# Forget gates in four column groups of TensorE, and the decay of four heads spread by four row groups

### Which function is being tuned?

```python
zf = (h @ w_in)[..., ZF:]                                    # 4 columns, one for each forgetting head
logf = jax.nn.log_sigmoid((zf + b_forget).astype(jnp.float32)).transpose(0, 2, 1)
c = jnp.cumsum(logf, axis=-1)                                # (B, 4, S)
s = q @ k.T * (hd ** -0.5)
s = s + c[:, :, :, None] - c[:, :, None, :]
s = jnp.where(kpos[None, :] <= qpos[:, None], s, -jnp.inf)
o = jax.nn.softmax(s, axis=-1) @ v
```

### Which lines change?

`forget_gates` took 16 products per layer with 128 tokens stationary and 4 columns moving. It now takes 8, with 32 columns of the parameter tile stationary (of which the first 4 are the weights that are wanted) and all 256 tokens moving, each into one of four 32-row strips of PSUM. VectorE copies the strips, and `add_forget_parts` sums them and turns the result by two products with a selection matrix `fsel`. `sum_decay` moves behind the first part of the values of pair 0, and takes its gate columns 32 rows apart from a zeroed tile `decay_apart`, so that head f's sums come out at row 32f. `spread_decay` then takes each head's row group of 32 rows, each into a PSUM bank of its own.

```diff
+        fsel = sb("fsel", [P, N_FOX])
...
-        cum_by_head = work[0:N_FOX, 2048:3072].rearrange("p (f s) -> p f s", f=N_FOX)
+        forget_parts = work[:, 5120:5376]
+        cum_by_head = work[:, 2048:2048 + SEQ]
+        decay_apart = work[:, 3072:3072 + TB * P].rearrange("p (t g c) -> p t g c", t=TB, g=N_FOX)
...
+        spread = [bank[:, 0:SEQ] for bank in (lo[:, 2, :], lo[:, 3, :], acc[:, 0, :], acc[:, 2, :])]
...
             def forget_gates(l):
+
                 pe.wait_ge(small_full, l * SMALL + SMALL)
+                for k in range(KB):
+                    q = slice(T * (k % 4), T * (k % 4 + 1))
+                    mm = nc.tensor.matmul(acc[q, 0, 0:SEQ], params[:, k * N_FOX:k * N_FOX + T], actT[:, k, :],
+                                          start=(k < 4), stop=(k >= 4), skip_group_check=True)
+                mm.then_inc(forget_parts_done, 1)
+
+            def add_forget_parts(l):
+
+                pe.wait_ge(forget_parts_copied, l + 1)
                 for t in range(TB):
-                    for k in range(KB):
-                        mm = nc.tensor.matmul(acc[:, 0, t * N_FOX:(t + 1) * N_FOX], actT[:, k, t * P:(t + 1) * P],
-                                              wf[:, k, :], start=(t == 0 and k == 0), stop=(k == KB - 1),
-                                              skip_group_check=True)
+                    mm = nc.tensor.matmul(acc[:, 0, SEQ + t * N_FOX:SEQ + (t + 1) * N_FOX],
+                                          forget_parts[:, t * P:(t + 1) * P], fsel[:], start=(t == 0), stop=True,
+                                          skip_group_check=True)
                 mm.then_inc(forget_z, 1)
...
-                nc.tensor.matmul(acc[0:N_FOX, 0, P:P + SEQ], fg[:, 5, 0, :], tri0, start=False, stop=False,
+                apart = [decay_apart[:, t].rearrange("p g c -> p (g c)") for t in range(TB)]
+                nc.tensor.matmul(acc[:, 0, P:P + SEQ], apart[0], tri0, start=False, stop=False,
                                  skip_group_check=True)
-                nc.tensor.matmul(acc[0:N_FOX, 0, 2 * P:P + SEQ], fg[:, 5, 1, :], tri0[:, 0:P], start=False,
+                nc.tensor.matmul(acc[:, 0, 2 * P:P + SEQ], apart[1], tri0[:, 0:P], start=False,
                                  stop=True, skip_group_check=True)
...
                 pe.wait_ge(cum_read, l + 1)
                 for f in range(N_FOX):
-                    mm = nc.tensor.matmul(lo[:, 2 + f // 2, (f % 2) * SEQ:(f % 2 + 1) * SEQ],
-                                          ones[0:N_FOX, :], cum_by_head[:, f, :], start=(f % 2 == 0), stop=True,
+                    rows = slice(f * T, (f + 1) * T)
+                    mm = nc.tensor.matmul(spread[f], ones[rows, :], cum_by_head[rows, :], start=True, stop=True,
                                           skip_group_check=True)
                 mm.then_inc(spread_done, 1)
...
+                    if p == 0:
+                        add_forget_parts(l)
                     queries_keys(l, p, second_half, fulls)
-                    if p == 0:
-                        pe.wait_ge(const_full, 16 * CONST_LOADS)
-                        sum_decay(l)
                     if p >= 2:
                         weigh_values(l, p - 2, ring_free[QK_SLOT[p]])
                     if p < 6:
                         release = {0: ring_free[QK_SLOT[0]], 1: ring_free[QK_SLOT[1]]}.get(p)
                         values(l, 1 + p // 2, (first_half, second_half)[p % 2], fulls, release)
+                    if p == 0:
+                        pe.wait_ge(const_full, 16 * CONST_LOADS)
+                        sum_decay(l)
...
+            v.wait_ge(ident_full, 16)
+            nc.vector.tensor_reduce(fsel[:], ident.rearrange("p (g c) -> p c g", g=4)[:, 0:N_FOX, :], AX.X, ALU.add)
...
+                v.wait_ge(forget_parts_done, l + 1)
+                nc.vector.tensor_copy(forget_parts, acc[:, 0, 0:SEQ]).then_inc(forget_parts_copied, 1)
                 v.wait_ge(forget_z, l + 1)
...
-                nc.vector.tensor_scalar(fg[:, 5], fg[:, 6], INV_SCALE, None, ALU.mult).then_inc(decay_ready, 1)
+                nc.vector.memset(decay_apart, 0.0)
+                step(nc.vector.tensor_scalar(fg[:, 5], fg[:, 6], INV_SCALE, None, ALU.mult))
+                nc.vector.tensor_copy(decay_apart[:, :, :, 0], fg[:, 5]).then_inc(decay_ready, 1)
...
-                nc.vector.tensor_tensor(cum_by_head, acc[0:N_FOX, 0, P:P + SEQ].unsqueeze(1).to_broadcast(
-                    [N_FOX, N_FOX, SEQ]), ident[0:N_FOX, 0:N_FOX].unsqueeze(2).to_broadcast([N_FOX, N_FOX, SEQ]),
-                    ALU.mult).then_inc(cum_read, 1)
+                nc.vector.tensor_copy(cum_by_head, acc[:, 0, P:P + SEQ]).then_inc(cum_read, 1)
```

More of the change, by code:

```diff
@@ L266, in build @@
         actT_dve = sem("actT_dve")
+        forget_parts_done = sem("forget_parts_done")
+        forget_parts_copied = sem("forget_parts_copied")
         forget_z = sem("forget_z")
@@ L1100, in _ @@
         def _(v):
-            DVE_STEPS = 108
+            DVE_STEPS = 109
             steps = [0]
@@ L1256, in _ @@
                 start = v.value_load(start_i[0:1, bass.ds(l, 1)], min_val=0, max_val=MOST * DEPTH)
+                v.wait_ge(forget_parts_done, l + 1)
+                nc.vector.tensor_copy(forget_parts, acc[:, 0, 0:SEQ]).then_inc(forget_parts_copied, 1)
                 v.wait_ge(forget_z, l + 1)
-                step(nc.vector.tensor_tensor(fg[:, 0], acc[:, 0, 0:TB * N_FOX].rearrange("p (t n) -> p t n", t=TB),
+                step(nc.vector.tensor_tensor(fg[:, 0], acc[:, 0, SEQ:SEQ + TB * N_FOX].rearrange("p (t n) -> p t n", t=TB),
                                              bf.to_broadcast([P, TB, N_FOX]), ALU.add))
@@ L1283, in _ @@
                         for f in range(N_FOX):
-                            at = (f % 2) * SEQ
-                            nc.vector.tensor_tensor(fox_bias[:, f, 0:P], lo[:, 2 + f // 2, at:at + P],
+                            nc.vector.tensor_tensor(fox_bias[:, f, 0:P], spread[f][:, 0:P],
                                                     cst[:, C_MFOX:C_MFOX + P], ALU.add)
-                            op = nc.vector.tensor_tensor(fox_bias[:, f, P:SKEYS], lo[:, 2 + f // 2, at:at + SEQ],
+                            op = nc.vector.tensor_tensor(fox_bias[:, f, P:SKEYS], spread[f],
                                                          cst[:, C_MFOX + P:C_MFOX + SKEYS], ALU.add)
```

### What did one profiled run look like?

The page is one execution under the profiler, slowest core; times in us unless marked ns, Lnnn a source line. Parts: engine busy times, 40 slices in busy tenths (PEclk is TensorE's granted clock), DMA queues, the critical chain, the costliest instruction groups (busy, mean ns, idle before and its releaser), DMA issues.

```text
span 1279.0 us, 17811 instructions
## 1 busy us (share of the span) xinstructions
PE 1088.4 (85%) x6296; PEld 583.8 (46%) x6297; DVE 349.0 (27%) x841; ACT 186.3 (15%) x376; POOL 4.6 (0%) x13
## 2 busy tenths in 40 slices
PE   7999978999976679678899998899999876776685
PEld 5676544444433333334567654445454333333242
DVE  0764551111111111112366454112012111111113
ACT  2233311000010000001323331001001000010000
POOL 0000000000000000000000000000000000000000
PEclk9999989999998889889899999999999988888888
DMA  9914399999999999999951435549999999999995
GB/s 375 397 64 156 127 425 415 422 422 428 427 427 430 427 429 427 429 398 423 419 202 66 163 126 239 221 175 392 428 380 429 428 427 429 427 429 426 429 404 219
DMA packets 37031, 444.63 MB, mean 348 GB/s; under 512 B 4352, under 2 KB 4608, under 8 KB 6144
## 3 DMA queue, kind: packets, MB, share of 16 engines
q1 hardware_dynamic: 35840, 439.91, 82.4%
q0 software_dynamic: 1152, 4.19, 0.8%
HBM read 443.04 MB, written 1.05 MB: 347 GB/s over the span
## 4 chain that ended last, share of the span: by engine, by line
PE 58%; DMA 36%; issue 3%; DVE 2%; DVEq 0%; ACT 0%; SPq 0%
DMA ring<-in_w_down_dram 36%; PE lo L613 12%; PE lo L625 10%; PE acc L524 9%; PE lo L600 5%; PE acc L502 5%; PE lo L725 3%; PE acc L588 3%; PE acc L686 2%; PE lo L588 1%; PE acc L566 1%; PE lo L554 1%; PE lo L543 1%; PE acc L792 1%; PE lo L541 1%
## 5 line engine op out<-in xcount | busy, mean ns | idle before, releaser
L625 PE MATMUL lo<-ring,work 128*32 128x512 f32 x2096 | 262.4, 642 | 135.8 <-DMA ring<-in_w_down_dram 112.6
L625 PEld LDWEIGHTS lo<-ring,work 128*32 128x32 f32 x2096 | 95.7, 115 | 280.5 <-DMA ring<-in_w_down_dram 128.1
L600 PEld LDWEIGHTS lo<-work,h 128*128 128x128 f32 x1152 | 149.8, 207 | 82.0 <-issue 78.3
L613 PE MATMUL lo<-ring,work 128*64 128x512 f32 x800 | 177.4, 599 | 9.5 <-DMA ring<-in_w_down_dram 3.6
L600 PE MATMUL lo<-work,h 128*128 128x128 f32 x1152 | 168.3, 299 | 14.3 <-issue 12.5
L524 PE MATMUL acc<-ring 128*128 128x256 f32 x512 | 119.2, 388 | 0.0
L613 PEld LDWEIGHTS lo<-ring,work 128*64 128x64 f32 x800 | 58.0, 138 | 123.8 <-issue 118.4
L524 PEld LDWEIGHTS acc<-ring 128*128 128x128 f32 x512 | 98.3, 195 | 20.1 <-issue 7.4
L1075 ACT ACTIVATE work<-lo 64x512 f32<-64x512 f32 x24 | 14.3, 594 | 485.8 <-PE lo L625 485.8
L1439 DVE COPY work<-lo 128x512 f32<-128x512 f32 x24 | 16.6, 692 | 213.1 <-PE lo L625 213.1
L1236 DVE COPY work<-lo 128x512 f32<-128x512 f32 x68 | 47.0, 692 | 75.8 <-PE lo L600 75.6
(11 more groups left out here) (195 smaller groups left out, 708.1 us busy)
## 6 DMA issues: line engine op xcount, KB each, us to landing
ring<-in_w_gate_dram SPq DMA_DIRECT2D x64, 2048.0 KB, 17.5
ring<-in_w_up_dram SPq DMA_DIRECT2D x64, 2048.0 KB, 24.7
ring<-in_w_down_dram SPq DMA_DIRECT2D x48, 2048.0 KB, 23.6
ring<-in_w_in_dram SPq DMA_DIRECT2D x24, 1024.0 KB, 26.2
work<-in_w_down_dram SPq DMA_DIRECT2D x16, 1024.0 KB, 25.7
ln_gb<-in_w_down_dram SPq DMA_DIRECT2D x16, 1024.0 KB, 27.6
ring<-in_w_out_dram SPq DMA_DIRECT2D x8, 1024.0 KB, 28.7
ln_gb<-in_ln_dram POOLq DMA_DIRECT2D x8, 512.0 KB, 11.6
```

The costliest lines, as they stand in the source:

```text
L600: mm = nc.tensor.matmul(lo[:, 2 + k // 4, (k % 4) * P:(k % 4 + 1) * P], h[:, t, k * P:(k + 1) * P], place_t[:, t], start=(k % 4 == 0 and t ...
L613: mm = nc.tensor.matmul(lo[half * W:(half + 1) * W, bank, :], lhsT, slot[:, at:at + 512], start=start, stop=stop, skip_group_check=True)
L625: return nc.tensor.matmul(lo[at * T:(at + 1) * T, bank, :], lhsT, slot[:, col:col + 512], start=start, stop=stop, skip_group_check=True)
```

### How fast was the old version?

| what | value |
|---|---|
| median of 3 runs | 1279.87 us (1277.7 to 1282.17) |
| profiled execution, its own time | 1280.67 us |
| its span | 1279.0 us |
| mean granted TensorE clock | 0.935 |
| TensorE products busy | 1088.4 us (85% of the span) |
| VectorE busy | 349.0 us (27%) |
| ScalarE busy | 186.3 us (15%) |
| DMA | 444.63 MB, mean 348 GB/s |
| chain that ended last | PE 58%, DMA 36%, issue 3%, DVE 2% |

### What was expected?

The prediction took TensorE alone to bound the kernel where the change acts. Savings of 3.3 us per layer, 6.6 in all, plus half of one clock dip, led to 1272.5 us, range 1268 to 1277.5.

### Did it help?

Faster: a run takes 0.81% less time than it did.

The changed kernel took 1267.28 us (median of 4 runs, 1266.94 to 1267.52). The kernel before, timed again beside it, took 1278.78 us (4 runs, 1276.24 to 1282.17). The ratio is 0.9919, with a 95% interval of 0.9894 to 0.9945: 10.4 us less by the ratio, 11.5 us by the medians.

A forecast was written before the change was run, and what follows sets the result against it.

The forecast's parts named there:

- TensorE alone sets the pace in the attention stage: From 45 to 110 us TensorE is always busy, DMA at 46%; time off its queue moves everything behind it.
- the gates would save 2.2 us per layer: Forget gates: 3.63 us removed per layer, 1.0 us for 16 new instructions and 0.45 us for adding strips; net 2.2 us.
- the spreading would save 1.2 us per layer: Decay spreading: 1.99 us for eight instructions in sequence becomes about 0.8 us with four row groups side by side.
- wider weights of the decay sums: Decay sums in each layer: their wider weights were to give back 0.1 us of the saving.
- a few tenths would be lost: Pair 1: the faster spreading uses up the rotary step's 1.4 us lead over the scores, perhaps losing a few tenths.
- the dip of layer 1 belongs to the spreading: Layer 1: the clock falls to 0.50 for about 3.4 us right behind the spreading, costing about 1.7 us.
- half of one: One clock dip per layer, about 1.7 us each; with the thin stretches gone, half of one dip was counted as saved.
- a dip might move: With the thin gate and spreading stretches gone, a clock dip may go, or move elsewhere; no separate size given.

### Why was the prediction right on the work and miscounted the falls of the clock?

The change made the kernel faster by 11.5 us (1278.78 to 1267.28 us, medians; ratio 0.9919, 0.9894 to 0.9945); the forecast was 1272.5 us, 7.4 us less than the kernel before. The main cause is the 3.6 us stretch of gate instructions that it took out of each layer: it cost its own time on TensorE, and with it came a dip, a stretch of some 3.4 us at a granted clock of 0.50, in every layer. The number that shows it: with the old gate instructions added to the whole change the kernel took 1278.82 us, the time of before, and both layers dipped again. With the gates changed alone the ratio to the kernel before was 0.9944 (7.2 us less), with the spreading changed alone 0.9965 (4.5 us less).

- That TensorE alone sets the pace in the attention stage, so that what leaves its queue comes off the end: right. It is busy for all of 45 to 110 us before and after. Of 4.76 us won by the middle of pair 1 in layer 0, 4.62 us were left at the end of the projection.
- That the gates would save 2.2 us per layer, because four column groups work side by side: right. From start to start they went from 3.49 to 1.00 us, and the step that adds the four strips cost 0.36 us, so 2.1 us were saved.
- That the spreading would save 1.2 us per layer: right, 1.92 to 0.64 us, 1.3 us saved. The wider weights of the decay sums, forecast to give 0.1 us back, gave nothing back: with the sums in their new place that group went from 1.65 us (31.60 to 33.25 us) to 1.47 us (31.73 to 33.20 us). Together the work came to 3.6 us per layer, where 3.3 us were forecast.
- That a few tenths would be lost where VectorE's rotary step ends just ahead of pair 1's scores: a little was, 4.76 - 4.63 = 0.13 us in layer 0. The 4.63 is the lead of the products behind those scores (55.20 to 50.57 us).
- That the dip of layer 1 belongs to the spreading, because it stood right behind it: wrong. With the old spreading kept and the gates changed, the products behind it ran in 3.72 us in both layers; with the new spreading and the old gates, layer 1 dipped all the same, right behind its gates. A second profile of the kernel before had the dip behind the spreading in layer 0 and behind both in layer 1.
- That "half of one" dip, 0.9 us, should be counted: this is the term that was mis-sized. Eight traces hold sixteen layers. In all ten with the old stretch, 32 instructions with one short stream behind each weight load, the clock dipped between the gates and the values of pair 1 (the second pair of heads), eleven dips in all. In the six without it, it dipped there in none. At 1.7 us each (8.84 against 7.15 us, or 5.41 against 3.72 us) the two that went are worth 3.4 us. But the prediction also said that a dip might move, and part of this did. From the projection to the first expert products the clock was at 0.50 for some 6.8 us in five of the six layers without the old stretch (3.4 us in the sixth), and in four of the ten with it (3.4 us in the other six). In the two profiled executions this gave back 1.8 us. No run shows whether the longer fall follows from the change.

The sum with the terms as the traces have them is 2 x 3.6 for the work, 2 x 1.7 for the dips, less 2 x 0.13 and less the 1.8 us given back: 8.5 us, and 8.5 us is also what the two profiled executions differ by without the stall named next (13.3 - 4.8). That the two agree to a tenth is in part luck, as the lead also moves by 0.4 us in one direction and 1.3 us in the other within the expert loops. Without the 1.8 us the sum would be 10.3 us, as the ratio gives 10.4; the ratio's interval (7.0 to 13.6 us) holds both, and also the 7.4 us that were forecast. So the traces show that the term for the dips was too small (1.6 us net or 3.4, for 0.9), while the times alone do not tell the forecast gain from the measured one. Of the 0.7 us by which 1267.28 us lies under the forecast range, nothing need be the change's: the kernel before, timed again, was 1.1 us lower itself.

The remaining 4.8 us between the two profiled executions are a stall of 3.23 us in the second layer's expert loop, with a gather at a low granted clock behind it. That stall stood in three of eight traces: both of the kernel before, and one with the gates changed alone. It was absent from two with TensorE's program as long as before (the spreading alone; the whole change with 24 idle instructions added, 1267.83 us) and present in one as short as after. So the length of that program alone is refuted as its cause. With the gates changed alone the ten runs fell into two groups 6.6 us apart, and the profiled one, with the stall, was in the upper. Whether the change makes the stall rarer is open, and if it does, some of the 10.4 us is that: the kernel before ranges over 12.7 us in 25 runs, the padded whole change over 7.4 us in 10.

What it is in the stretch that lowers the clock is open too. TensorE shows as busy in all of it. It is not the 4 columns: 32 columns per instruction left the time (1276.66 us) and both dips as they were. The order, the length of the stretch and its weight loads were not varied one by one. The Trainium skill, "TensorE: Matmul & The Clock Gate", section "What's actually happening", says that activity releases the throttle and that the rest state is the lower clock. The traces agree in the level (0.50), and show that a row of products that counts as 100% busy can still be followed by it. The same page, in its "K is binary" note, says that this gate's clock has only the two levels, and the windows that lie wholly inside a dip (0.50) and outside (1.00) agree.

### What carries over to other kernels?

Look for stretches on TensorE where each weight load of 128 columns is followed by a short stream: here they cost 0.11 us for each instruction, with 4 columns streamed or with 32, and where the engine sets the pace they can cost half as much again in the clock behind them (1.7 us behind 3.6). Making the narrow operand the stationary one, in column groups, took both away here. A dip that stands right behind a step in one trace need not be that step's; take a second profile of the same kernel, and a variant for each suspect, before giving it a price. And follow the granted clock to the end of the stage: a fall that is gone in one place may be longer in the next.

### What did the runs show of the hardware that was not expected?

- 32 gate instructions with 32 columns took 3.65 us, with 4 columns 3.63 us: eight times the columns cost nothing.
- A stretch shown as 100% busy at a granted clock of 1.00 (19.4 to 23.0 us) was followed by 0.50 in ten layers of ten, at once or up to 20 us later. It cost 1.7 us behind the stretch of 3.6 us. Where the same 32 instructions stood behind the new gates, the clock stayed at 0.50 twice as long, some 6.8 us, and cost 3.4 us per layer.
- The same kernel, profiled twice, had its dips in other places: behind the gates in layer 0 and the spreading in layer 1 the first time, behind the spreading in layer 0 and behind both in layer 1 the second time.
- The kernel before spreads over 12.7 us (1271.73 to 1284.41 us in 25 runs). Both of its profiled executions hold a stall of 3.2 to 3.7 us at one place of the expert loop, with 3 instruction fetches in the window around it; the traces without the stall have none there. 24 more instructions on TensorE in each layer, placed where it waits, cost nothing that could be measured (1267.83 against 1267.28 us).
